# A chunk-wise recurrence whose seven middle chunks are written out, or run as a hardware loop

**Profiler page.** The page is one execution under the profiler, slowest core; times in us unless marked ns, Lnnn a source line. Parts: engine busy times, 40 slices in busy tenths (PEclk is TensorE's granted clock), DMA queues, the critical chain, the costliest instruction groups (busy, mean ns, idle before and its releaser), DMA issues.

```text
span 3711.9 us, 75903 instructions
## 1 busy us (share of the span) xinstructions
PE 3438.9 (93%) x32526; PEld 3281.3 (88%) x32526; DVE 1803.0 (49%) x2237; ACT 1100.3 (30%) x1660; POOL 1114.4 (30%) x506
## 2 busy tenths in 40 slices
PE   8999797999999999999997886998799999999989
PEld 7998686999999999889997444898799999999989
DVE  1562553675444544655412225443466445544574
ACT  2365553341112111231003335333242121111141
POOL 2333311543333333333332000000254333333333
PEclk9999898999999999999998997999899999999999
DMA  3111002111111111112211004111211111111111
GB/s 133 49 55 53 16 0 96 63 52 40 45 45 40 45 40 45 52 59 89 82 63 64 6 0 146 20 21 62 84 58 52 45 41 44 45 40 45 41 46 74
DMA packets 69637, 194.56 MB, mean 52 GB/s; under 512 B 23328, under 2 KB 24608, under 8 KB 68832
## 3 DMA queue, kind: packets, MB, share of 16 engines
q1 hardware_dynamic: 57536, 150.76, 12.3%
q10 hardware_dynamic: 11936, 41.34, 2.9%
HBM read 163.82 MB, written 28.25 MB: 52 GB/s over the span
## 4 chain that ended last, share of the span: by engine, by line
PE 84%; DVE 8%; ACT 4%; issue 3%; ACTq 0%; DMA 0%; POOL 0%; DVEq 0%; SPq 0%; POOLq 0%; PEldq 0%
PE PS L756 55%; PE PS L773 11%; PE PS L1011 8%; PE PS L788 2%; PE PS L1405 1%; PE PS L1021 1%; PE PS L1494 1%; DVE XL L2379 1%; PE PS L1383 1%; PE PS L1451 1%; PE PS L1380 1%; ACT XH L1759 1%; DVE Y L2373 1%; PE PS L1365 0%; ACT Y L1761 0%
## 5 line engine op out<-in xcount | busy, mean ns | idle before, releaser
L868 POOL TENSOR_TENSOR WHI<-RAW,EPS 128x1024 fp32r<-128x1024 f32 x234 | 452.7, 1935 | 2393.0 <-PE PS L756 1346.7
L756 PE MATMUL PS<-XH,WHI 128*128 128x274 f32 x3936 | 1142.0, 290 | 11.4 <-ACT RN L1631 6.3
L756 PE MATMUL PS<-XL,WHI 128*128 128x274 f32 x3936 | 1141.5, 290 | 0.0
L756 PE MATMUL PS<-XH,WLO 128*128 128x274 f32 x3936 | 1139.8, 290 | 0.0
L756 PEld LDWEIGHTS PS<-XH,WHI 128*128 128x128 f32 x3936 | 743.9, 189 | 14.4 <-issue 8.0
L756 PEld LDWEIGHTS PS<-XL,WHI 128*128 128x128 f32 x3936 | 745.2, 189 | 0.0
L756 PEld LDWEIGHTS PS<-XH,WLO 128*128 128x128 f32 x3936 | 744.7, 189 | 0.0
L871 POOL TENSOR_TENSOR WLO<-RAW,WHI 128x1024 fp32r<-128x1024 f32 x234 | 605.5, 2588 | 18.4
L756 PE MATMUL PS<-HH,WHI 128*128 128x274 f32 x1280 | 372.1, 291 | 0.0
L756 PE MATMUL PS<-HH,WLO 128*128 128x274 f32 x1280 | 370.3, 289 | 0.0
L756 PE MATMUL PS<-HL,WHI 128*128 128x274 f32 x1280 | 369.4, 289 | 0.0
(11 more groups left out here) (476 smaller groups left out, 5450.2 us busy)
## 6 DMA issues: line engine op xcount, KB each, us to landing
RAW<-in_units SPq DMA_DIRECT2D x234, 512.0 KB, 3.3
c_rows<-DX ACTq DMA_DIRECT2D x14, 548.0 KB, 2.7
RKV<-c_rows SPq DMA_DIRECT2D x4, 1644.0 KB, 9.8
X<-in_x SPq DMA_DIRECT2D x8, 548.0 KB, 9.3
XR<-in_x ACTq DMA_DIRECT2D x8, 548.0 KB, 12.5
bonus_gate_rows<-BG SPq DMA_DIRECT2D x4, 1096.0 KB, 5.0
XR<-x_rows ACTq DMA_DIRECT2D x8, 548.0 KB, 6.9
CIN<-c_rows SPq DMA_DIRECT2D x34, 128.0 KB, 3.3
```

The costliest lines, as they stand in the source:

```text
L756: last = nc.tensor.matmul(PS[:, 4 * slot + b, 0:width], wt[:, ring, w], r[:, k, b * width:(b + 1) * width], start=n == 0, stop=n == 3 * nk ...
L868: nc.gpsimd.tensor_tensor(WHI[:, s, :], RAW[:, s, :], ZERO.to_broadcast([128, 1024]), ALU.add)\
```

**Timings so far.**

| what | value |
|---|---|
| time, median of 3 | 3713.68 us (3712.43 to 3715.75) |
| the profiled execution | 3713.68 us, span 3711.9 us |
| granted clock, mean | 0.968 |
| PE busy | 3438.9 us (93%), x32526 |
| PEld busy | 3281.3 us (88%) |
| DVE busy | 1803.0 us (49%) |
| ACT busy | 1100.3 us (30%) |
| POOL busy | 1114.4 us (30%) |
| DMA queue q8, instruction | 136 packets, 2.23 MB |

**Reference program.**

```python
def step(s, xs):
    r_t, w_t, k_t, v_t, a_t, b_t = xs
    sa = jnp.einsum('bhvk,bhk->bhv', s, a_t)
    s = s * w_t[:, :, None, :] + sa[..., None] * b_t[:, :, None, :] + v_t[..., None] * k_t[:, :, None, :]
    return s, jnp.einsum('bhvk,bhk->bhv', s, r_t)
```

**Modification.** The branch of `run_chunks` that writes its iterations out goes away, so RWKV-7's iterations 1 to 7 run as a hardware loop (`Fori`) on TensorE, ScalarE and VectorE; SyncE's seven iterations of loads too. The DeltaNet's calls lose the two empty functions that told them to loop and stay a loop; VectorE's call there keeps its own two. `(i, 0)` and `(i, -1)` name the chunks by the loop's register, where `(0, i)` and `(0, i - 1)` named them by a number.

```diff
--- before.py
+++ after.py
@@ -671,12 +671,6 @@
 
             return ds(8 * j[0] + (8 * j[1] + 4 * p), 4)
 
-        def in_loop(i):
-            pass
-
-        def in_line():
-            pass
-
         def run_chunks(eng, do, first_half=FIRST, second_half=SECOND, sample=C_SAMPLE, loop_start=None, loop_end=None):
 
             def together(j0, p0, j1, p1):
@@ -689,16 +683,13 @@
             for x in first_half:
                 do(x, (0, 0), 0)
             together((0, 0), 1, (0, 0), 0)
-            if loop_start:
-                with eng.Fori(1, count) as i:
+            with eng.Fori(1, count) as i:
+                if loop_start:
                     loop_start(i)
-                    together((i, 0), 0, (i, -1), 1)
-                    together((i, 0), 1, (i, 0), 0)
+                together((i, 0), 0, (i, -1), 1)
+                together((i, 0), 1, (i, 0), 0)
+            if loop_end:
                 loop_end()
-            else:
-                for i in range(1, count):
-                    together((0, i), 0, (0, i - 1), 1)
-                    together((0, i), 1, (0, i), 0)
             together(sample, 0, (0, count - 1), 1)
             for x in second_half:
                 do(x, sample, 0)
@@ -835,11 +826,11 @@
             for p in range(2):
                 load_tokens(p, chunk_columns((0, 0), p))
             sp.dma_start(MB[1][:, :, :], io["s_c"]).then_inc(c_state_in, 16)
-            for i in range(7):
+            with sp.Fori(0, 7) as i:
                 for p in range(2):
-                    sp.wait_ge(c_pe[p], C_PE.at((0, i), "vt"))
-                    sp.wait_ge(c_dve[p], C_DVE.at((0, i), "rs"))
-                    load_tokens(p, chunk_columns((0, i + 1), p))
+                    sp.wait_ge(c_pe[p], C_PE.at((i, 0), "vt"))
+                    sp.wait_ge(c_dve[p], C_DVE.at((i, 0), "rs"))
+                    load_tokens(p, chunk_columns((i, 1), p))
             sp.wait_ge(c_pe[0], C_PE.at((0, 7), "vt"))
             sp.wait_ge(c_dve[0], C_DVE.at((0, 7), "rs"))
             load_tokens(0, chunk_columns(C_SAMPLE, 0))
@@ -901,7 +892,7 @@
                     nc.gpsimd.tensor_tensor(XL[:, m, 4:NT], XCQ[:, m, 4:NT], XH[:, m, 4:NT], ALU.subtract)\
                       .then_inc(rg_split, 1)
 
-            run_chunks(pool, g_step, G_FIRST, G_SECOND, G_SAMPLE, in_loop, in_line)
+            run_chunks(pool, g_step, G_FIRST, G_SECOND, G_SAMPLE)
 
             def low(n):
                 for k in range(POOL_LOWS):
@@ -1101,7 +1092,7 @@
                     last.then_inc(s, 1)
                     by_head(b + 3, KO[p], VN[p]).then_inc(s, 1)
 
-            run_chunks(pe, g_step, G_FIRST, G_SECOND, G_SAMPLE, in_loop, in_line)
+            run_chunks(pe, g_step, G_FIRST, G_SECOND, G_SAMPLE)
 
             def o_squares_summed(h, m, place):
                 pe.wait_ge(o_square, 4 * h + m + 1)
@@ -1692,7 +1683,7 @@
                     act.wait_ge(gdn_pe[p], G_PE.at(j, "o"))
                     nc.scalar.activation(OT[:, :, ds(t0, n)], per_head(b + 2)[:, :, 0:n], ACT.Copy).then_inc(s, 1)
 
-            run_chunks(act, g_step, G_FIRST, G_SECOND, G_SAMPLE, in_loop, in_line)
+            run_chunks(act, g_step, G_FIRST, G_SECOND, G_SAMPLE)
             act.wait_ge(gdn_dve[1], G_DVE.at((0, 3), "s"))
             act.dma_start(io["s_b_p"], SP[:, :, :]).then_inc(state_out, 16)
             act.wait_ge(gdn_dve[0], G_DVE.at(G_SAMPLE, "s"))
```

**Predicted.** The prediction took TensorE to bound the RWKV-7 recurrence. It added 3.5 us for jumps and 4.9 us for register waits: 3713.7 + 8.4, about 3722 us, with a range from 3711 to 3745 us.

**Outcome.** Slower: a run takes 1.3% more time than it did.

The changed kernel takes 3762.67 us (median of 4 runs, 3760.87 to 3763.13) against 3713.31 us before: 49.4 us slower, a ratio of 1.0131 (95% interval 1.0113 to 1.0148). It lies above the forecast range of 3711 to 3745 us.

What follows compares the result with a forecast made beforehand.

Steps and rivals of the forecast that it cites:

- the direction and the bound: RWKV-7 recurrence: TensorE bounds it, nothing is removed, a jump and register work are added; chance of slower by over 0.2% 0.53.
- the term for the jump: TensorE's loop in the RWKV-7 recurrence: 7 turns x 0.5 us for the jump back, 3.5 us.
- register waits at 4.9 us: RWKV-7 recurrence: 14 half-chunks x 0.35 us, for longer gaps at some semaphore waits and a later ScalarE copy.
- The prediction's other observation: DeltaNet stage: VectorE's last operation to waiting matmuls takes 0.12 us in loop and straight code, so most register work hides.
- the way to the other side: RWKV-7 recurrence: a loop avoids straight code's 0.3 to 0.5 us issue gaps and the jump hides; kernel near 3710 us.

**Why the prediction was wrong.**

**The main cause.** The written-out iterations became a loop whose body, about 1788 TensorE instructions (864 matmuls, as many weight loads, some 60 others), does not stay in TensorE's instruction memory. At each of the six jumps back TensorE stood idle for about 3 us and, eight matmuls on, for 2 us more; each of these twelve gaps ended 1.2 to 1.9 us behind the landing of a 16 KB packet of instructions. In and behind the gaps it ran 51 to 96 matmuls at the lower of its two clock levels. A turn took 39.0 us (the six turns between the branches at 2379.00 and 2613.22 us) instead of 31.6 us (the same work written out six times, from 2352.80 to 2542.10 us in the kernel before); six times 7.5 us is 45 us, and the stage grew by 44.7 us of the 49.4 us that the kernel lost. With TensorE alone written out again the kernel took 3717.2 us against 3715.4 us, so the loops of the other engines cost nothing that shows. With two iterations a turn, and so two jumps instead of six, 17.3 us were lost. With the body cut to 1356 instructions, by leaving out a quarter of the stage's matmuls, the loop took 3679.5 us and the same code written out 3682.3 us. And the DeltaNet's loop, whose jump takes 0.2 us at 1458 instructions, got jumps of 3.3 us and more when repeated products, which change no result, brought it to 1650 or 1842.

**Right: the direction and the bound.** The prediction said that TensorE bounds the stage, at 206.90 of 220 us busy, that the change adds a jump and register work and takes no arithmetic away, and that matmuls of 32 ns leave little queued work to cover a jump. That held.

**Wrong: the term for the jump.** The prediction took 0.5 us for a jump, by the longest gap without a cause in a turn of the DeltaNet's loop, times seven: 3.5 us. There are six jumps back, as the seventh turn leaves the loop, and each cost about 7.5 us, fifteen times as much. The step that failed is the comparison itself: that gap, at 491.86 us, was a gap of VectorE in the middle of a turn, not TensorE's jump, and the DeltaNet's loop is short enough to stay in the instruction memory. The prediction never counted the instructions of the two bodies. 1458 against 1788 looks like a small difference, and the limit lies between them, between 1458 and 1650.

**Missing: the clock.** Each jump's two gaps left TensorE nearly idle for some 6 us; within them the granted clock fell to 0.50 and stood there for 3.4 to 6.8 us, six times in the stage; before, it was 1.00 throughout the middle of it. Over the six turns the gaps over 0.15 us between matmul starts add up to 56.4 us, against 22.5 us for the same work in the kernel before: 5.6 us of the 7.5 us a turn. The six stretches at 0.50 hold 458 matmuls, which start 53 ns apart instead of 32 ns: an estimate of 1.6 us a turn. The prediction had no such term.

**Wrong: register waits at 4.9 us.** The prediction gave 0.35 us to each half of a turn, 14 in all, for semaphore values worked out in registers. The kernel with TensorE written out kept those waits on the other engines and lost 1.8 us, within its interval of none; the kernel with the body cut short kept them on every engine and was no slower than written-out code. These times alone would not exclude 4.9 us with certainty, but the jumps leave nothing over for the waits: 45 us by the turns, and the stage grew by 44.7 us. The prediction's other observation, that a gap of 0.12 us from VectorE to TensorE is the same in a loop and in straight code, was the better guide.

**Partly right: the way to the other side.** The prediction said that straight code shows irregular gaps which a loop might avoid, if they come from fetching fresh code. One that it named, of 0.35 us, ends at 2453.51 us, 1.3 us behind the landing of a packet of instructions. With a quarter of the matmuls left out, TensorE's gaps without a cause over 200 us were 13.4 us in written-out code and 2.7 us in the loop, and the stage took 245.8 against 240.1 us (first to last matmul). All eleven gaps over 0.8 us between matmul starts in that written-out code end 1.2 to 1.6 us behind the landing of a packet. Not all that the loop avoids is won: its waits for ScalarE are 23.4 us, against 15.1 us in the written-out code. The whole kernel's 2.7 us less is inside the intervals. So the gaps can be avoided by a loop that stays resident; the changed one does not.

**Where the limit lies.** The Trainium skill, Runtime: NRT & Kernel Launch, section Instruction fetch mechanics, states that instructions come in 16 KiB blocks of 256, that TensorE's instruction memory is 128 KiB or 2048 instructions, and that a taken branch whose target lies outside the current window of two pages (a page is such a block) stalls until the target page has been fetched. The trace agrees on the blocks (10 packets, 0.16 MB) and on the stall (3.3 to 4.0 us). It agrees with neither size: 1788 instructions are fewer than 2048 and did not stay, and 1458 are more than two blocks and did, with jumps of 0.2 us and no packet. The measurement decides.

**What to carry to other kernels.**

Before turning written-out code into a loop on TensorE, count the instructions of one turn, weight loads, register and semaphore instructions included, and compare with a loop of the same kernel whose jump is known to be short. If the body is too long, each jump back costs the fetch and a stretch at low clock afterwards, about 8 us here, where TensorE bounds the stage. The other engines' loops cost nothing that shows here. Put several iterations in a turn, so that there are fewer jumps, or cut the body until it stays resident: a resident loop of short matmuls ran without instruction packets, and no slower than written-out code within some 6 us.

**What the runs showed of the hardware.**

- The time of a taken branch on TensorE is 0.21 to 0.23 us up to 1458 instructions a turn, and 3.3 to 4.0 us from 1650 on. The limit between them was not narrowed further.
- A long jump has two waits: the next matmuls (1 in the DeltaNet, 8 in RWKV-7) come after the first, then follows a second of 1.8 to 3.0 us. Both are waits for code: in the four kernels with long jumps each gap ends 1.2 to 1.9 us behind the landing of a 16 KB packet, 24 of 24.
- The granted clock falls to 0.50 within such a pair of gaps and stays there for 3.4 to 6.8 us, although TensorE is over 90% busy before and after in RWKV-7's stage (24.30 of 25.50 us).
- Written-out code has waits of its own: with three quarters of the matmuls and all of the other engines' work, TensorE's gaps without a visible cause grew to 13.4 us in 200 us, from 2.9 us in 220 us in the full kernel, and the resident loop had 2.7 us. The eleven that are over 0.8 us end 1.2 to 1.6 us behind a packet of instructions. Why there are more of them than in the full kernel, which takes in more instructions per us (48 packets in 220 us, against 37 in 200 us), stays open.
